# Gate products of the recurrent blocks as three products of rounded and rest parts, placed later in the weight chunk

**Profiler page.** The page is one execution under the profiler, slowest core; times in us unless marked ns, Lnnn a source line. Parts: engine busy times, 40 slices in busy tenths (PEclk is TensorE's granted clock), DMA queues, the critical chain, the costliest instruction groups (busy, mean ns, idle before and its releaser), DMA issues. The chain is left out here.

```text
span 874.7 us, 12294 instructions
## 1 busy us (share of the span) xinstructions
PE 835.7 (96%) x4949; PEld 550.1 (63%) x4949; DVE 401.1 (46%) x605; ACT 278.4 (32%) x451; POOL 44.5 (5%) x79
## 2 busy tenths in 40 slices
PE   7999999999999999999999999999999999888993
PEld 7999999999999988877443444434444344233331
DVE  6865555557787754556133222322223222221226
ACT  5544444447777743442111111101111011001113
POOL 4000000001322400000000000000000000000000
PEclk8999999999999999999999999999999999999997
DMA  9555555557565488668999999999999999999992
GB/s 256 147 147 145 145 145 144 144 161 195 161 191 160 142 293 337 238 241 308 399 424 421 420 422 419 421 421 421 421 421 421 421 422 421 422 421 422 421 391 111
DMA packets 128815, 266.42 MB, mean 305 GB/s; under 512 B 9618, under 2 KB 93683, under 8 KB 104435
## 3 DMA queue, kind: packets, MB, share of 16 engines
q1 hardware_dynamic: 128594, 265.76, 81.1%
q10 hardware_dynamic: 178, 0.05, 0.0%
HBM read 263.69 MB, written 2.10 MB: 304 GB/s over the span
## 5 line engine op out<-in xcount | busy, mean ns | idle before, releaser
L1741 PE MATMUL ps<-w_slot,x_t 128*64 128x512 f32 x976 | 239.6, 600 | 5.6 <-DMA w_slot<-in_exp_w_up 5.6
L1457 PE MATMUL ps<-xt_hi,w_hi 128*128 128x272 f32 (+1 forms) x640 | 163.7, 290 | 2.2 <-DVE xt_lo L959 2.2
L1458 PE MATMUL ps<-xt_lo,w_hi 128*128 128x272 f32 (+1 forms) x640 | 160.4, 286 | 0.0
L1741 PEld LDWEIGHTS ps<-w_slot,x_t 128*64 128x64 f32 x976 | 75.7, 136 | 123.4 <-issue 122.7
L947 DVE TENSOR_TENSOR w_lo<-raw,w_hi 128x2048 fp32r<-128x2048 f32 x56 | 127.8, 2286 | 41.3 <-ACT w_hi L687 41.2
L1279 DVE SCALAR_TENSOR_TENSOR h_res<-ps,gates,h_res 128x1024 f32<-128x1024 f32 x64 | 81.9, 1283 | 134.7 <-PE ps L1768 134.7
L687 ACT ACTIVATE w_hi<-raw 128x2048 fp32r<-128x2048 f32 x56 | 107.1, 1915 | 91.1 <-DMA raw<-in_w_in 51.4
L1457 PEld LDWEIGHTS ps<-xt_hi,w_hi 128*128 128x128 f32 x640 | 120.9, 189 | 5.7 <-issue 5.3
L1458 PEld LDWEIGHTS ps<-xt_lo,w_hi 128*128 128x128 f32 x640 | 120.8, 189 | 0.3
L1758 PE MATMUL ps<-w_slot,h_f 128*64 128x512 f32 x424 | 97.5, 605 | 5.5 <-DVE h_f L1288 5.2
L1462 PE MATMUL ps<-xt_hi,w_lo 128*128 128x272 f32 (+1 forms) x640 | 87.9, 286 | 0.0
(11 more groups left out here) (260 smaller groups left out, 817.5 us busy)
## 6 DMA issues: line engine op xcount, KB each, us to landing
w_slot<-in_exp_w_gate SPq DMA_DIRECT2D x61, 1024.0 KB, 18.8
w_slot<-in_exp_w_up SPq DMA_DIRECT2D x61, 1024.0 KB, 19.3
w_slot<-in_exp_w_down SPq DMA_DIRECT2D x53, 1024.0 KB, 18.0
raw<-in_w_in SPq DMA_DIRECT2D x40, 1024.0 KB, 5.7
raw<-in_w_out SPq DMA_DIRECT2D x16, 1024.0 KB, 5.0
w_late<-in_exp_w_down SPq DMA_DIRECT2D x6, 1024.0 KB, 20.6
w_slot<-in_exp_w_down SPq DMA_DIRECT2D x8, 512.0 KB, 16.3
w_late<-in_exp_w_up SPq DMA_DIRECT2D x3, 1024.0 KB, 14.7
```

Source lines behind the costliest of these rows:

```text
L1457: eng.matmul(o, w_hi[s][:, k, :], act_hi[:, k, t0:], start=(k == 0), stop=False, skip_group_check=True)
L1458: eng.matmul(o, w_hi[s][:, k, :], act_lo[:, k, t0:], start=False, stop=False, skip_group_check=True)
L1741: ins = eng.matmul(ps[side * C:(side + 1) * C, bank, :], x(2 * j + c), w_slot[slots[side]][:, half, c * F:(c + 1) * F], start=(j + c == 0) ...
```

**Old kernel.**

| | before |
|---|---|
| median of 3 runs | 877.64 us (876.5 to 878.82) |
| the profiled execution's own time | 876.48 us |
| its span in the trace | 874.7 us |
| TensorE busy | 835.7 us, 96% of the span |
| VectorE busy | 401.1 us, 46% |
| ScalarE busy | 278.4 us, 32% |
| granted TensorE clock, mean | 0.988 |
| recurrent blocks, 201 to 297 us: TensorE busy | 96.0 of 96.0 us |
| the same stretch: VectorE busy, ScalarE busy | 74.75 us, 73.60 us |

**Task.**

```python
proj = rmsnorm(h, norm1_g) @ w_in
u, yg, q, k, v = jnp.split(proj, splits, axis=-1)

def rg_lru_mixer(u, yg, ...):
    xc = conv_b + sum(conv_w[k] * shifted(u, k) for k in range(4))     # causal convolution
    xh = xc.reshape(B, T, 8, 128)
    r = sigmoid(einsum('btgi,gij->btgj', xh, wa) + ba)                 # the gate products
    i = sigmoid(einsum('btgi,gij->btgj', xh, wx) + bx)
    a = exp(-8 * r * softplus(-lru_a_param))
    b = sqrt(-expm1(2 * log_a)) * (i * xc)
    return linear_scan(a, b) * gelu(yg)

h += concat(lru_out, att_out) @ w_out
h += moe(rmsnorm(h, norm2_g))        # 4 groups of 4 experts, top 2 in the top group
```

**Patch.**

`g_w` is rounded on ScalarE (`g_hi`) and its rest taken on VectorE (`g_lo`), before the `u_pad` copy and before the convolution. `xc` is rounded on ScalarE behind the second weight rounding (`xc_hi`), and its rest is taken on VectorE in front of the rest of the next weight chunk (`xc_lo`). TensorE makes three products per gate of these parts, six in all instead of two, and makes them in front of step 12 of the 16 products with `w_lo`, so that 4 products of the chunk follow. The new tiles `xc_hi` and `xc_lo` lie on memory that the attention used.

```diff
+        S_AT = WREG + 4 * (2 * KC * T + TX + 2 * T + NT * P + P)
+        xc_hi, _, XC_LO = place("xc_hi", [P, T], F32R, S_AT)
+        xc_lo = place("xc_lo", [P, T], F32R, XC_LO)[0]
...
@@ ScalarE, lru(i, b)
                 split(0)
                 if not peeled:
                     mix_lru(g - 2)
+                eng.wait_ge(gates_in[b], 32 * (i + 1))
+                at_least(eng, gates_done, g)
+                eng.activation(g_hi[:, :, :], g_w[:, b, :, :], ACT.Copy).then_inc(g_hi_ready, 1)
                 eng.wait_ge(chunk_done, n + 1)
                 at_least(eng, xc_ready, g)
                 eng.activation(u_pad[:, CONVW - 1:], ps[:, 0, 0:T], ACT.Copy).then_inc(acc_out, 1)
...
                 split(1)
+                eng.wait_ge(xc_ready, g + 1)
+                eng.activation(xc_hi[:, :], xc[:, :], ACT.Copy).then_inc(xc_hi_ready, 1)
 
                 eng.wait_ge(gates_done, g + 1)
                 at_least(eng, ix_ready, g)
@@ VectorE, lru(i, b)
+                def gate_rest():
+                    eng.wait_ge(g_hi_ready, g + 1)
+                    at_least(eng, gates_done, g)
+                    eng.tensor_tensor(g_lo[:, :, :], g_w[:, b, :, :], g_hi[:, :, :].bitcast(F32), ALU.subtract)\
+                       .then_inc(g_lo_ready, 1)
+
+                def xc_rest():
+                    eng.wait_ge(xc_hi_ready, g + 1)
+                    eng.tensor_tensor(xc_lo[:, :], xc[:, :], xc_hi[:, :].bitcast(F32), ALU.subtract).then_inc(xc_lo_ready, 1)
+
+                gate_rest()
                 eng.wait_ge(acc_out, n + 1)
                 for k in range(CONVW):
...
                 ins.then_inc(xc_ready, 1)
                 if peeled and b == 0:
                     o_norm(HEADS - 1)
-                else:
+                xc_rest()
+                if not (peeled and b == 0):
                     lo(n + 2, (s + 2) % RING)
@@ TensorE
             def gates(g, b, i):
-                eng.wait_ge(xc_ready, g + 1)
-                eng.wait_ge(gates_in[b], 32 * (i + 1))
+                eng.wait_ge(g_lo_ready, g + 1)
+                eng.wait_ge(xc_lo_ready, g + 1)
                 at_least(eng, th_ri_ready, 2 * g)
...
-                eng.matmul(ps[:, 3, 0:T], g_w[:, b, 0, :], xc[:, :], start=True, stop=True)
-                eng.matmul(ps[:, 4, 0:T], g_w[:, b, 1, :], xc[:, :], start=True, stop=True).then_inc(gates_done, 1)
+                for k in range(2):
+                    o = ps[:, 3 + k, 0:T]
+                    eng.matmul(o, g_hi[:, k, :], xc_hi[:, :], start=True, stop=False)
+                    eng.matmul(o, g_hi[:, k, :], xc_lo[:, :], start=False, stop=False)
+                    ins = eng.matmul(o, g_lo[:, k, :], xc_hi[:, :], start=False, stop=True)
+                ins.then_inc(gates_done, 1)
...
                 chunk(n + 1, 2 * b + 1, 1, xt_hi, xt_lo, NM,
-                      extras=early + [(14, gates_turn_o if is0(i) and b == 1 else lambda: gates(g, b, i))])
+                      extras=early + [(KC + 12, gates_turn_o if is0(i) and b == 1 else lambda: gates(g, b, i))])
```

More of the change, by code:

```diff
@@ L203, in build @@
         (xt_hi, xt_lo, q_t, k_t, v_t, v_tm, v_meta, s_sb, a_sb, at_x, at_m, o_sb, u_pad, yg_t, xc, th_ri, a_t, tg,
-         lr1, lr2, lr3, gl1, gl2, hs_t, g_w, lru_f, junk_a) = region(
+         lr1, lr2, lr3, gl1, gl2, hs_t, g_w, lru_f, junk_a, g_hi, g_lo) = region(
             WREG, limit, ("xt_hi", [P, KC, T], F32R), ("xt_lo", [P, KC, T], F32R),
@@ L212, in build @@
             ("gl2", [P, 2, TX], F32), ("hs_t", [P, 2, T], F32), ("g_w", [P, 2, 2, P], F32), ("lru_f", [P, TX], F32),
-            ("junk_a", [P, NT, P], F32))
+            ("junk_a", [P, NT, P], F32), ("g_hi", [P, 2, P], F32R), ("g_lo", [P, 2, P], F32R))
         PHASE1_END = region_end[0]
+        S_AT = WREG + 4 * (2 * KC * T + TX + 2 * T + NT * P + P)
+        xc_hi, _, XC_LO = place("xc_hi", [P, T], F32R, S_AT)
+        xc_lo = place("xc_lo", [P, T], F32R, XC_LO)[0]
         HN_HI = STAGE + RING_BYTES * OUT_RING
@@ L322, in build @@
             sem("xc_ready"), sem("gates_done"), sem("th_ri_ready"), sem("ix_ready"), sem("at_ready"))
+        g_hi_ready, g_lo_ready, xc_hi_ready, xc_lo_ready = (sem("g_hi_ready"), sem("g_lo_ready"), sem("xc_hi_ready"),
+                                                            sem("xc_lo_ready"))
         q_ready, sqrt_ready, scanned, lru_ready = sem("q_ready"), sem("sqrt_ready"), sem("scanned"), sem("lru_ready")
```

**Estimate beforehand.** A ring of gate products, ScalarE and VectorE was to bound recurrent blocks at 13.5 us instead of 12.79: six steps +4.3, first step -0.4, end about +0.4, so +4.3 us and 881.9 us, range 877.8 to 885.5.

**Effect.** The kernel needs nearly the same time, 0.39% more.

The changed kernel takes 880.0 us, the median of 11 runs (877.67 to 884.5), against 877.26 us for the kernel before beside it (11 runs, 876.01 to 879.72). The ratio is 1.0039 with a 95% interval of 1.0022 to 1.0055: slower by 2.7 us by the medians, and by 1.9 to 4.8 us by the interval.

A forecast was written before the change was run, and what follows sets the result against it.

The forecast's parts named there:

- the limit before: Recurrent blocks: TensorE has no gap, 12.79 us a block; ScalarE idles just 0.54 us before copying the next `u_pad`.
- Six products of rounded operands: Gate products on TensorE: six at 0.125 us each take 0.75 against about 0.98, saving 0.23 us a block.
- TensorE's own block: Recurrent block by TensorE alone after the change: about 12.4 us, with the small wait for `xc` gone.
- A ring of 12.1 us: Gate products, ScalarE and VectorE per block: 1.26 to ScalarE's answer, 7.77 block work, 3.09 from `u_pad` to gate products.
- The sum of 13.45 us: Ring of 12.1 plus 0.54 idle, roundings about 0.4 and 0.7, VectorE's rest about 0.45, less 0.23 on TensorE.
- an addition of 0.05 us: 13.45 taken as 13.5: the rest of `xc` delays VectorE's next weight rests, whose results ScalarE's square root waits for.
- Six steps at 13.5 us: Recurrent block steps after the TensorE-bound start: 13.5 against 12.79 us each, +4.3 us over the kernel before.
- the first step: Start of the recurrent blocks: the first two have looser chains and stay TensorE-bound, giving -0.4 us.
- the end: End term of the sum over the block steps: about +0.4 us.
- The other side: Roundings fall into ScalarE's and VectorE's idle time: 12.4 us period, 2.7 us saved, 875.0 us; faster by over 0.3%: 0.13.

**Why the forecast of a slower kernel came true, and where its reasons were off.**

The main cause: the change made TensorE's part of a recurrent block shorter (12.8 to 12.4 us), and a ring of ScalarE and VectorE around it longer. The ring runs from the `u_pad` copy through the convolution, the two parts of `xc`, two weight rests and three products on VectorE to ScalarE's square root and the next `u_pad` copy. It grew from 12.0 to 13.5 us, and in the last four of the eight blocks it sets the pace: TensorE idles 0.8 us in front of the gate products of each. With the rounding and rest of `xc` alone taken out of the changed kernel (a reduced computation, `xc` with its rounded part only) a block takes 12.4 us, and the stretch of eight blocks 94.6 us instead of 99.7.

Point by point:

- TensorE was said to be the limit before, but only just, with ScalarE idling 0.54 us ahead of the `u_pad` copy. Right. With the gate products moved late and nothing else, a block took 12.59 us and the time 0.9992 of before (0.9977 to 1.0007).
- Six products of rounded operands were priced at 0.75 us against 0.98 for the two in full precision, and TensorE's own block at 12.4 us. The block is right: 12.42 us was measured with the six products and no rounding in the loop. The saving was a little less than the 0.23 us forecast: the two full-precision products at the same late place gave 12.59, 0.17 more.
- A ring of 12.1 us was said to grow to about 13.5 us by the rounding of the gate weights (0.4), the rounding of `xc` with its handover (0.7) and its rest (0.45). The 13.5 us came true (13.50 and 13.51), but by luck, for the path was another. The sum of 13.45 us ran through the gate products and ScalarE's answer to them. In the changed kernel that path is 12.9 us: 4.02 us from the `u_pad` copy to the gate products (4.24 by the terms of the sum), 1.10 to ScalarE's answer (1.03) and 7.79 of work to the next copy (8.17), and then 0.60 us in which ScalarE waits for VectorE before its square root. With 1.7 us taken off ScalarE's part of it (the GELU tanh and a table load moved into idle time) the block did not become shorter; it became 13.62 us, and the wait for VectorE grew to 2.30 us. The prediction had the path that does close the ring, through the weight rests on VectorE to the square root, as an addition of 0.05 us.
- That path grows by 0.93 us for the parts of `xc` in front of the weight rests, by 0.31 for the rounding of `g_w` in front of `u_pad`, and by 0.55 for a collision that the prediction did not have; ScalarE's other steps between square root and `u_pad` follow each other 0.3 us more closely. That is 1.5 us, from 12.0 to 13.5. The collision: VectorE's two products in front of the square root took 0.64 and 0.86 us (0.43 and 0.52 before), since GpSimd's GELU step had begun 0.14 us earlier. With full-precision products in place of the six and all roundings kept, GpSimd came 0.03 us after VectorE, the products took 0.44 and 0.52 us, and the block 13.09 us, set there by the path through the slower gate products. The six faster products thus cost 0.4 us a block, by when they end. Without the collision the changed kernel's block would be about 13.0 us, an estimate: 13.51 less 0.55. That the collision made up for the path that was wrong is the luck in the 13.5 us. No run takes GpSimd's step away alone.
- That bears on a page: the Trainium skill, in "SBUF — State Buffer", section "SBUF: two separate sides", says that VectorE and GpSimd share a pair of ports as an exclusive lock, which a VectorE instruction with two inputs in SBUF needs against a GpSimd instruction that reads SBUF, and that the one that starts first keeps it for its whole instruction while the other is blocked. The trace agrees: the one that began second grew, VectorE's products by 0.2 and 0.34 us, GpSimd's step from 0.49 to 0.68, and a weight rest, in the kernel with the early GELU tanh, from 2.28 to 2.83.
- Six steps at 13.5 us were to give +4.3 us over before, the first step -0.4 and the end +0.4. This is the step that missed in size: the six steps gave +3.1 us, since the second and the third took only 12.64 and 12.85 us. The slack at the start lasts two blocks longer than I took it to: from the second `u_pad` copy to the third the ring took only 12.80 us, and though it took 13.64 to the fourth, the gate products of the third block still stood 4.81 us behind their copy (224.59 to 229.40), where the ring needs 4.02. The first step gave -0.3 and the ends together -0.1, in sum +2.7 us, and 2.7 us were timed. So 881.9 us were forecast and 880.0 measured; the ratio's interval is 1.9 to 4.8 us, so that the two 2.7 us agree so well is partly chance.
- The other side was that the roundings fall into idle time: 875.0 us. For the rounding of the gate weights this is possible. With it, for the next block, in ScalarE's wait for the gate products, a block took 13.21 us instead of 13.51, and the whole kernel 1.0009 of the time before (1.0000 to 1.0019) instead of 1.0039; the stretch became 2.6 us shorter, about 1.0 us of it because the last two blocks were taken out of VectorE's loop as well. For the rounding and rest of `xc`, which stand ahead of the weight rests on VectorE by program order, no such place was tried.

What stays open: the two kernels without the rounding of `xc`, one with the rounding of the gate weights and one without it, shorten the stretch by 2.4 us in the trace, yet their timed medians lie only 0.7 and 1.1 us under the kernel before. With the GELU tanh moved earlier it is the other way round: 3.3 us longer in the trace, 4.5 by the medians. So the block times rest on one trace for each kernel, and the timed runs bear out only the larger differences. Not tried was another order of VectorE's weight rests and products, with all the work kept.

**What to carry to other kernels.**

When the busiest engine has no gap, find the second ring and its slack before making that engine faster: here 0.5 us of slack stood against 1.5 us more on a path over two engines. Their busy share of the whole program, 46% and 32% before, hid how little room there was: in the stretch with the recurrent blocks they were 78% and 77% busy. Follow the ring through program order too, as a step that waits for nothing still stands behind everything that its engine issued before. A new rounding step is free only where its engine would idle; place it by the wait, not by the data's readiness. And a loop can cost by itself: out of the loop, the same convolution of VectorE took some 0.5 us less.

**What the runs showed of the hardware that I had not expected.**

- VectorE and GpSimd slow each other according to who begins first, and 0.2 us decide it. Beginning 0.14 us late, a VectorE product of 128x272 took 0.64 us instead of 0.44; beginning 0.03 us early it took 0.44 and GpSimd's step 0.68 instead of 0.49. A weight rest of 2.28 us that began 0.11 us behind a GpSimd step took 2.83.
- Three products with a rounded operand of 272 columns take 0.375 us and a full-precision product 0.49, by the distance of the starts; with both at the same place in the chunk a block with two full-precision products took 0.17 us more than one with six of rounded operands, 0.46 a product. Splitting saves TensorE about a fifth even with three products.
- In the profiled run of the kernel with the late place alone, the granted clock was 0.75 between 396 and 406 us, and 1.00 in that of the kernel before. The 24 small products that keep TensorE running there took 5.47 us instead of 2.92, and the experts' first product came 3 us later after the output projection's last. Such a dip is as large as the effects studied here, so the stretch of the eight blocks was compared and not the span alone.
